# Layer 1 of a two-group transformer trunk: the prompts' output projection and FFN moved between the latents' attention tiles

### What does this kernel compute?

```python
# layer 1 (odd): windowed GQA, 16 heads, 2 kv heads, head dim 64, a sink logit for each head
h = rmsnorm(x, g_mix_norm[1]) * (1 + sc1) + sh1
q, k, v = split(h @ w_in_o)                    # latents: rotary on q and k
# prompts: dense attention over their own 256 tokens
# latents: keys within +-128 tokens, and 512 cached context keys, in one softmax
x = x + g1 * (attention @ w_out_o)             # 1024 -> 1024
h = rmsnorm(x, g_ffn_norm[1]) * (1 + sc2) + sh2
gate, val = split(h @ w_up)                    # 1024 -> 2 * 2816
gate = depthwise_conv3(gate) + conv_b
x = x + g2 * ((silu(gate) * val) @ w_down)     # 2816 -> 1024
y = rmsnorm(x, g_final)
```

### What was edited?

The prompts' attention of layer 1 becomes a call of its own. The latents' call gets a `fill`: three callbacks that put extra work after a given tile's own on PE, ACT and DVE. From tile 7 it places the prompts' output projection (one of 8 output slabs each 3 tiles) with its norm, and from tile 42 the prompts' whole FFN up phase, two `jj` for each unit of 9 tiles. For that the attention gives up two accumulator banks (`one`), its last copies go to ScalarE (`evacuate`), the softmax denominator is inverted by DVE's reciprocal (before: Ln and Exp on ScalarE), the final product goes to GpSimd (`pool`), and Silu is made of Tanh on ScalarE and a further VectorE operation (`up_silu`). Two of the eight down slabs of the prompts run ahead of the latents' output projection and six after it; the latents' up and down phases then follow alone. Layer 1's up weights are loaded twice, once for each group. In both layers the latents' output projection goes chunk by chunk, and the first chunk no longer waits for the last attention unit.

```diff
+        def norm_part_dve(N, c):
+            g = N.out0 + c
+            if g >= 3:
+                V.wait_ge(n_out.sem, g - 2)
+            V.tensor_tensor(tm[g % 3][:, 0:N.n], N.x(c), N.rs[:, 0:N.n], ALU.mult).then_inc(n_mul.sem, n_mul.one())
+        def norm_part_act(N, c, l, k, j, dst):
+            g = N.out0 + c
+            A.wait_ge(n_mul.sem, g + 1)
+            A.activation(dst[:, c, :], tm[g % 3][:, 0:N.n], AF.Identity, bias=mod_sh(l, k, c, j),
+                         scale=gm[l][k][:, c, j:j + 1]).then_inc(n_out.sem, n_out.one())
         def norm_apply(N, l, k, j, dst):
-            n = N.n
             V.wait_ge(n_rs.sem, N.ready)
             N.out0 = n_out.n
             for c in range(8):
-                g = N.out0 + c
-                if g >= 3:
-                    V.wait_ge(n_out.sem, g - 2)
-                V.tensor_tensor(tm[g % 3][:, 0:n], N.x(c), N.rs[:, 0:n], ALU.mult).then_inc(n_mul.sem, n_mul.one())
-                A.wait_ge(n_mul.sem, g + 1)
-                A.activation(dst[:, c, :], tm[g % 3][:, 0:n], AF.Identity, bias=mod_sh(l, k, c, j),
-                             scale=gm[l][k][:, c, j:j + 1]).then_inc(n_out.sem, n_out.one())
+                norm_part_dve(N, c)
+                norm_part_act(N, c, l, k, j, dst)
...
-                un["acc"] = [hold(4 + 2 * (u % 2) + half, readers=2, told=False) for half in range(2)]
+                un["acc"] = [hold((4 if un.get("one") else 4 + 2 * (u % 2)) + half, readers=2, told=False) for half in range(2)]
...
+                    if fill is not None:
+                        fill[0](t)
...
+                def evacuate(u):
+                    a1, w = units[u]["acc"][1], units[u]["w"]
+                    A.wait_ge(hp_pv.sem, base_pv + units[u]["t0"] + len(units[u]["tiles"]))
+                    if u >= 2:
+                        A.wait_ge(hp_fin.sem, base_fin + u - 1)
+                    s1 = units[u]["sink"][1]
+                    A.copy(ot[u % 2][64:128, 0:w], banks[a1.b][64:128, 0:w]).then_inc(a1.empty, 1)
+                    A.activation(rt[u % 2][64:128, 0:w], banks[a1.b][0:64, 0:w], AF.Identity, bias=esink[0:64, s1:s1 + 1]).then_inc(a1.empty, 1)
...
+                    if fill is not None and u >= 1 and ti == 2:
+                        evacuate(u - 1)
...
+                    e = G if un.get("pool") else V
+                    e.wait_ge(hp_rl.sem, base_rl + u + 1)
+                    e.tensor_tensor(un["out"], ot[u % 2][:, 0:w], rt[u % 2][:, 0:w], ALU.mult).then_inc(hp_fin.sem, hp_fin.one())
+                def recip(u):
+                    r_ = rt[u % 2]
+                    w = units[u]["w"]
+                    a1 = units[u]["acc"][1]
+                    V.wait_ge(a1.empty, a1.done)
+                    V.reciprocal(r_[:, 0:w], r_[:, 0:w]).then_inc(hp_rl.sem, hp_rl.one())
+                    scale_out(u)
...
+                        if fill is not None and u >= 1 and ti == 3:
+                            recip(u - 1)
...
-            work = [(m, ch, hold(ring(5))) for m in range(8) for ch in chunks]
+            work = [(m, ch, hold(ring(5))) for ch in chunks for m in range(8)]
...
-                dwork = [(m, ch, hold(ring(5))) for ch in chunks for m in range(8)]
+                dwork = [(m, ch, hold(ring(5))) for ch in chunks for m in ms]
...
+        pair_attention(units, True)
+        mem.free("QcP", "KcP", "VcP")
+        units = []
...
+        hop = [hold(6) for m in range(8)]
+        NP2 = Norm(lambda c: xTp[:, c, :], TP, bank=7)
+        NP2.add_parts(range(8))
+        p_base = ff_act.n
+        hgv = [(hold(6, by=ff_c2, at=p_base + j + 1), hold(7, by=ff_act, at=p_base + j + 1)) for j in range(NJ)]
+        p_acted = p_base + NJ
+        OP0, FF0 = 7, 45
...
+        def op_pe(m, part):
+            h = hop[m]
+            if part == 0:
+                room(h)
+                if m == 0:
+                    T.wait_ge(ld_wouto.sem, ld_wouto.n)
+                    T.wait_ge(hp_fin.sem, p_fin)
+            for kc in range(4 * part, 4 * part + 4):
+                ins = T.matmul(banks[h.b], wouto[:, kc, m * 128:(m + 1) * 128], OTp[:, kc, :], start=(kc == 0), stop=(kc == 7))
+            if part == 1:
+                ins.then_inc(h.full, 1)
+        def op_dve(m):
+            h = hop[m]
+            V.wait_ge(h.full, h.at)
+            V.scalar_tensor_tensor(xTp[:, m, :], banks[h.b], mod_gate(1, 0, m, 0), xTp[:, m, :], ALU.mult, ALU.add).then_inc(h.empty, 1)
+        def op_act(m):
+            A.wait_ge(hop[m].empty, hop[m].done)
+            square_part(NP2, m)
...
+        def up_pe(j, what, part):
+            q, h = NJ + j, hgv[j][what]
+            if part == 0:
+                T.wait_ge(ld_up[q % 4].sem, 16 * (q // 4 + 1))
+                room(h)
+            for kc in range(4 * part, 4 * part + 4):
+                if j == 0 and what == 0:
+                    T.wait_ge(n_out.sem, NP2.out0 + kc + 1)
+                ins = T.matmul(banks[h.b], wup[q % 4][:, kc, 128 * what:128 * what + 128], h2p[:, kc, :], start=(kc == 0), stop=(kc == 7))
+            if part == 1:
+                ins.then_inc(h.full, 1)
+        def up_c1(j):
+            hg = hgv[j][0]
+            A.wait_ge(hg.full, hg.at)
+            if j >= 4:
+                A.wait_ge(ff_act.sem, p_base + j - 3)
+            A.activation(ct[j % 4][:], banks[hg.b], AF.Identity, bias=cb1[:, j:j + 1], scale=cw1[:, j, 1:2]).then_inc(ff_c1.sem, ff_c1.one())
+        def up_left(j):
+            c_ = ct[j % 4][:].rearrange("p (s t) -> p s t", s=2)
+            g_ = banks[hgv[j][0].b].rearrange("p (s t) -> p s t", s=2)
+            V.wait_ge(ff_c1.sem, p_base + j + 1)
+            V.scalar_tensor_tensor(c_[:, :, 1:SEQ], g_[:, :, 0:SEQ - 1], cw1[:, j, 0:1], c_[:, :, 1:SEQ], ALU.mult, ALU.add
+                                   ).then_inc(ff_c3.sem, ff_c3.one())
+        def up_right(j):
+            c_ = ct[j % 4][:].rearrange("p (s t) -> p s t", s=2)
+            g_ = banks[hgv[j][0].b].rearrange("p (s t) -> p s t", s=2)
+            V.wait_ge(ff_c3.sem, j + 1)
+            V.scalar_tensor_tensor(c_[:, :, 0:SEQ - 1], g_[:, :, 1:SEQ], cw1[:, j, 2:3], c_[:, :, 0:SEQ - 1], ALU.mult, ALU.add
+                                   ).then_inc(ff_c2.sem, ff_c2.one())
+        def up_tanh(j):
+            A.wait_ge(ff_c2.sem, p_base + j + 1)
+            if j >= 2:
+                A.wait_ge(ff_act.sem, p_base + j - 1)
+            A.activation(th[j % 2][:], ct[j % 4][:], AF.Tanh, scale=0.5).then_inc(ff_silu.sem, ff_silu.one())
+        def up_silu(j):
+            V.wait_ge(ff_silu.sem, p_base + j + 1)
+            V.scalar_tensor_tensor(th[j % 2][:], th[j % 2][:], 1.0, ct[j % 4][:], ALU.add, ALU.mult).then_inc(ff_s.sem, ff_s.one())
+        def up_mult(j):
+            hv = hgv[j][1]
+            V.wait_ge(hv.full, hv.at)
+            V.wait_ge(ff_s.sem, j + 1)
+            V.scalar_tensor_tensor(actP[:, j, :], banks[hv.b], 0.5, th[j % 2][:], ALU.mult, ALU.mult).then_inc(ff_act.sem, ff_act.one())
+        def up_next(j):
+            G.wait_ge(hgv[j][1].full, hgv[j][1].at)
+            up_load(NJ + j + 4)
...
+        def fill_pe(t):
+            m, r = divmod(t - OP0, 3)
+            if 0 <= m < 8 and r < 2:
+                op_pe(m, r)
+            if 1 <= m <= 8 and r == 2:
+                sum_part(NP2, m - 1)
+            j, ti = 2 * ((t - FF0) // 9), (t - FF0) % 9
+            if t == FF0 - 3:
+                up_pe(0, 0, 0)
+                up_pe(0, 0, 1)
+            if t >= FF0:
+                for jj, what, part in {0: [(j + 1, 0, 0)], 1: [(j + 1, 0, 1)], 2: [(j, 1, 0), (j, 1, 1)], 4: [(j + 2, 0, 0)],
+                                       5: [(j + 2, 0, 1)], 7: [(j + 1, 1, 0)], 8: [(j + 1, 1, 1)]}.get(ti, ()):
+                    if jj < NJ:
+                        up_pe(jj, what, part)
+        def fill_act(t):
+            m, r = divmod(t - OP0 - 1, 3)
+            if 0 <= m < 8 and r == 2:
+                op_act(m)
+            if t == OP0 + 27:
+                norm_rstd(NP2)
+            if OP0 + 29 <= t < OP0 + 33:
+                norm_part_act(NP2, 2 * (t - OP0 - 29), 1, 1, 0, h2p)
+                norm_part_act(NP2, 2 * (t - OP0 - 29) + 1, 1, 1, 0, h2p)
+            j, ti = 2 * ((t - FF0) // 9), (t - FF0) % 9
+            if t == FF0 - 2:
+                up_c1(0)
+            if t == FF0:
+                up_tanh(0)
+            if t >= FF0:
+                if ti == 1:
+                    up_c1(j + 1)
+                if ti == 4:
+                    up_tanh(j + 1)
+                if ti == 5 and j + 2 < NJ:
+                    up_c1(j + 2)
+                if ti == 8 and j + 2 < NJ:
+                    up_tanh(j + 2)
+        def fill_dve(t):
+            m, r = divmod(t - OP0, 3)
+            if 0 <= m < 8 and r == 1:
+                op_dve(m)
+            if OP0 + 28 <= t < OP0 + 32:
+                if t == OP0 + 28:
+                    V.wait_ge(n_rs.sem, NP2.ready)
+                norm_part_dve(NP2, 2 * (t - OP0 - 28))
```

(106 more changed lines are left out.)

55 lines of the change are left out of this document (32 added, 23 removed).

### Where does the old version spend its time?

How to read it: one execution, slowest core, us unless ns; L and a number is a source line. 1 busy time by engine, 2 the same in 40 slices (tenths; PEclk the granted TensorE clock), 3 DMA queues, 4 the chain that set the end, 5 groups by cost and what they waited for, 6 DMA issues and landing times.

```text
span 1457.2 us, 24793 instructions; the slowest of 8 cores (1441.7 to 1457.2 us)
## 1 busy us (share of the span) xinstructions
PE 1269.5 (87%) x7479; PEld 624.3 (43%) x7479; DVE 704.0 (48%) x1257; ACT 795.9 (55%) x1308; POOL 80.1 (5%) x145
## 2 busy tenths in 40 slices
PE   2745788779999999799999999989699898999996
PEld 1323344332222333345555555545233355666542
DVE  0435556455332233357656631157755548666422
ACT  2534456658999999765333321174777637444221
POOL 1040010000000000010111000000000000110000
PEclk9975777679999999989999999999655599999998
DMA  9995332205000000094888453650000001994002
GB/s 181 214 164 98 94 45 73 88 29 94 1 1 1 1 1 1 1 157 71 147 144 140 80 93 61 98 102 1 1 1 2 1 1 22 166 165 69 1 36 81
DMA packets 28587, 99.38 MB, mean 68 GB/s; under 512 B 4720, under 2 KB 8208, under 8 KB 27184
## 3 DMA queue, kind: packets, MB, share of 16 engines
q0 software_dynamic: 19568, 74.76, 31.2%
q1 hardware_dynamic: 8896, 23.02, 5.1%
HBM read 165.37 MB, written 5.83 MB: 117 GB/s over the span
## 4 chain that ended last, share of the span: by engine, by line
PE 77%; DVE 7%; DMA 6%; issue 5%; ACT 3%; POOL 1%; DVEq 0%; ACTq 0%; SPq 0%; POOLq 0%
PE ps L1521 24%; PE ps L786 13%; PE ps L1601 12%; PE ps L798 12%; PE ps L978 4%; PE ps L1064 4%; DMA wkv<-w_kv 3%; DMA xTs<-xc 2%; PE ps L423 2%; ACT pt L824 1%; PE ps L1701 1%; DMA wm<-w_mod 1%; PE ps L1035 1%; POOL sqw L542 1%; PE ps L341 1%
## 5 line engine op out<-in xcount | busy, mean ns | idle before, releaser
L824 ACT ACTIVATE pt<-ps 128x772 bf16<-128x772 f32 (+7 forms) x496 | 352.8, 741 | 83.1 <-PE ps L798 75.3
L1521 PE MATMUL ps<-h2s,wup 128*128 128x387 bf16 (+3 forms) x1408 | 200.4, 300 | 0.0
L1536 ACT ACTIVATE ct<-ps,consts 128x512 f32<-128x512 f32 (+2 forms) x132 | 88.3, 671 | 186.8 <-PE ps L1521 162.2
L1521 PE MATMUL ps<-h2p,wup 128*128 128x512 bf16 x704 | 163.3, 385 | 6.0 <-ACT h2p L463 2.5
L1521 PEld LDWEIGHTS ps<-h2s,wup 128*128 128x128 bf16 x1408 | 135.6, 97 | 59.2
L1561 DVE SCALAR_TENSOR_TENSOR ct<-ps,consts,ct 128x510 f32<-128x510 f32 (+3 forms) x132 | 81.4, 617 | 100.5 <-ACT ct L1536 99.0
L857 DVE COPY rt<-ps 64x386 f32<-64x386 f32 (+1 forms) x24 | 14.5, 605 | 199.1 <-PE ps L786 199.1
L1521 PEld LDWEIGHTS ps<-h2p,wup 128*128 128x128 bf16 x704 | 68.9, 99 | 86.8 <-issue 13.4
L1601 PE MATMUL ps<-actT,wdn 128*128 128x386 bf16 (+1 forms) x528 | 99.2, 343 | 0.0
L1564 DVE SCALAR_TENSOR_TENSOR ct<-ps,consts,ct 128x510 f32<-128x510 f32 (+3 forms) x132 | 81.5, 618 | 14.5 <-DVE ct L1561 0.9
L798 PE MATMUL ps<-QbT,KbT 96*128 96x386 bf16 x320 | 77.9, 324 | 12.0 <-issue 6.6
(11 more groups left out here) (226 smaller groups left out, 1696.0 us busy)
## 6 DMA issues: line engine op xcount, KB each, us to landing
wup<-w_up_r POOLq DMA_DIRECT2D x44, 512.0 KB, 7.3
wmx<-w_mod POOLq DMA_DIRECT2D x24, 512.0 KB, 6.8
wm<-w_mod POOLq DMA_DIRECT2D x19, 512.0 KB, 7.8
wdn<-w_down_r POOLq DMA_DIRECT2D x8, 704.0 KB, 8.0
wdx<-w_down_r POOLq DMA_DIRECT2D x8, 704.0 KB, 19.1
woute<-w_out_e POOLq DMA_DIRECT2D x2, 2048.0 KB, 20.8
xTs<-xc SPq DMA_DIRECT2D x2, 1544.0 KB, 25.8
w<-w_mod POOLq DMA_DIRECT2D x5, 512.0 KB, 27.3
```

The source lines that it names most:

```text
L824: A.activation(pt[t % 6][:nk, :, a:b], ps[:nk, h.b:h.b + 2, a:b], AF.Exp, scale=un["scale"]).then_inc(h.empty, 1)
L1521: ins = T.matmul(banks[h.b][:, 0:c1 - c0], wup[q % 4][:, kc, w0:w0 + 128], U["h"][:, kc, c0:c1], start=(kc == 0), stop=(kc == 7))
L1536: A.activation(ct[i % 4][:, 0:v1 - v0], banks[hg.b][:, s_:s_ + v1 - v0], AF.Identity, bias=cb[:, jj:jj + 1], scale=cw[:, jj, 1:2]).then_in ...
```

### How fast was the old version?

| | before |
|---|---|
| time, median of 3 | 1457.31 us |
| the three times | 1452.15, 1457.31, 1576.58 us |
| the profiled execution | 1458.22 us |
| span of its slowest core (core 2) | 1457.2 us |
| spans of the cores | 1441.7 to 1457.2 us |
| PE busy | 1269.5 us, 87% |
| ACT busy | 795.9 us, 55% |
| DVE busy | 704.0 us, 48% |
| POOL busy | 80.1 us, 5% |
| POOL DMA issues of `wup` | 44 of 512 KB, 7.3 us to landing |

### Faster or slower?

New time over old: 0.987, so faster.

The changed kernel takes 1434.12 us (median of 4, 1432.42 to 1435.33) against 1457.48 us (median of 4); the ratio is 0.987, with a 95% interval of 0.984 to 0.990. It is faster, by 1.0 to 1.6%. One of the four executions of the kernel before, at 1576.58 us, was in a slower state, in which the cores of a die run at a lower clock, and is left out of the ratio.

The account below looks back on a forecast made before the run. TensorE was taken to bind, at half clock in layer 1's latents' attention and full clock in the up phase. Removing 111 us and adding 76 nets 35 less, so 1422; predicted 1420 us, 8 times in 10 between 1388 and 1465.

Parts of the forecast that it names:

- 76 us added in the attention: Layer 1's latents' attention: 193 us with the prompts' work in place of 120, plus 3 us between the two attention calls.
- 111 removed elsewhere: Work leaving the end: projection 17 us, up matmuls 75, wait for wup 5.9, norm gap 9, and some 5 in layer 0.
- TensorE at half clock binds the attention.: Layer 1's latents' attention: TensorE was taken as the binding engine, 28.9 of 30 us busy at a granted clock of 0.50.
- The filled attention, 193 us where 120 stood: Layer 1's latents' attention: eleven units at 13 us make 143 us, the five before them 50, at full clock.
- the seam: Between layer 1's two attention calls, now separate: 3 us added.
- The 106 us that were to go behind the attention: After layer 1's attention: projection and norm sums 17 us, prompts' up matmuls 75, wait for wup 5.9, norm gap 9 leave.
- the weights' wait: The wait for wup, the up phase's weights, behind layer 1's attention: 5.9 us were to go.
- the norm gap: Between layer 1's output projection and up phase: about 9 us were to go.
- Splitting the down phase is neutral.: Layer 1's down phase, prompts' slabs apart from the latents': claimed to cost or gain nothing.
- Some 5 us in layer 0, where its projection no longer waits for the last unit.: Layer 0's output projection: some 5 us saved by no longer waiting for the last attention unit.
- The strongest way to slower: Layer 1's filled attention: clock stays at 0.5, TensorE needs about 285 us instead of 193, kernel about 1510; slower by over 2%: 0.17.
- The other doubt, the rate of the weights: Latents' up phase in layer 1: weights must come twice as fast per item, near the 141 GB/s seen.

### Why was the prediction right on the direction and 14 us too hopeful?

The forecast was 1420 us (1388 to 1465), by 76 us added in the attention and 111 removed elsewhere. The kernel took 1434.1. The gain of 1.3% is also less than the forecast thought most likely: it gave faster by over 2% a chance of 0.58, and within 2% one of 0.25.

**The main cause of the gain.** In the kernel before, the latents' attention ran at a granted TensorE clock of 0.50 and in hand-offs between engines, 0.83 us a tile. The change puts 416 matmuls of 512 columns of the prompts' projection and up phase into it, the clock goes to 1.00 in the filled units (0.92 in the mean of the latents' attention), and the attention then holds 89 us of further matmuls (213,000 columns at 2.4 GHz) for 70.7 us more in that stretch, while 89.3 us go behind it. With the very same instructions, but the prompts' work written behind the attention, the clock stayed at 0.50 in the attention and the kernel took 1525.6 us, 1.051 times the kernel before; with it between the tiles the ratio is 0.987. So it is the place among the tiles that pays, and not the new sharing out over the engines, which alone makes the attention 20 us longer. (Some 53 of the 74 us lost by that variant come behind the attention, where the prompts' work runs by itself with one bank each for gate and value, so the two ratios don't measure the place alone.) The Trainium skill (TensorE: Matmul & The Clock Gate, Part 1) says that "the default state is throttled, and activity releases the throttle"; the runs agree so far, 0.50 without the added matmuls and 1.00 with them, but at 0.50 the profile has TensorE busy for 28.7 of 30 us, and that did not release it.

**"TensorE at half clock binds the attention."** Half right, and only until the clock rises. At 0.50 one added matmul, 0.21 us, made a tile 1.00 us long where it had been 0.83, so TensorE did bind. But two unread matmuls of 128 rows by 257 columns added to each tile of the kernel before brought the clock to 1.00 on all cores, and the attention still took 7.5 us longer, not less. One a tile left the clock going between 0.50 and 1.00; in stretches at 1.00 a tile took 0.83 us, as before at 0.50, with TensorE busy for 16.65 of 20 us. The gain of the clock is room, and it is only had by filling it with work that is needed. What holds the 0.83 us at full clock, presumably the hand-offs between the engines, was not isolated, and a tile at full clock without an added matmul was not seen.

**The filled attention, 193 us where 120 stood, with 3 for the seam.** Close, but partly by luck. The stretch grew by 70.7 us where I had 76, and two misses made up for each other. From first to last value matmul, the five units that carry the projection and its norm took 62 us where I had 50, and the eleven behind them, with two slabs of the up phase in each, 124.5 where I had 143. That is 187 us for 122.5 before, and the rest of the stretch, the seam, grew by 6 us where I had 3. A filled unit took 11.5 us against my 13, which were 10 of TensorE and 3 of waiting: TensorE was busy for all 11.5 us, VectorE for 9.5, and they hardly waited. The first five were held up around the norm, where TensorE was busy for 14.1 of 22 us at a mean clock of 0.69. The reciprocal took 1.76 us (1.7 forecast).

**The 106 us that were to go behind the attention** (17 for the projection, 75 for the up matmuls, 5.9 for the weights' wait, 9 for the norm gap). This is the step that failed: 89.3 went. The matmuls did leave: TensorE's busy time there fell from 270.6 to 177.2 us, by 93.4. (The rows give 15.6 us for the projection, 8 groups at 1.73 and their sums, and not 17.) The norm gap went too; of its 9 us the profile counts some 4 as idle and the rest as busy, since the first eight up matmuls came 0.7 us apart, as the norm's output did. What the forecast had wrong is the other idle time: TensorE's idle time as a whole rose, from 24.2 to 28.4 us. First, the 5.9 us of the weights' wait were misread. That is the length of the transfer of `wup` in the chain; TensorE itself stood idle for 0 to 2.4 us of it, by core, so no more than that could be won, and on core 7 it is 2.6 us in the changed kernel. Second, new stops came. The prompts' final scaling on VectorE (5.4 us) went ahead of the latents' up phase, which took 84.2 us on core 7 and 82.3 on core 0; with the scaling moved behind it and the items in plain order it took 77.5 on core 0, all waits at its head were gone, and the kernel took 0.983 of the kernel before (0.981 to 0.985; the changed kernel 0.984 to 0.990, so it is the stretch that shows it). The down phase waited 2.4 us for its first operand, and ScalarE now loads its table for the last norm at the very end, 1.3 us. And the norms' sums waited 7.9 us for their squares, where they had waited 3.2; this was read from the trace and not tried.

**"Splitting the down phase is neutral."** A term put at nothing, and it is not nothing. The prompts' two and six down slabs each end in a drain, product, update, square and sum one after another, in which TensorE stood idle for 1.58 and 1.56 us on core 7. The kernel before had one such drain, at the end of its down phase, and the changed one has that as well. So some 3 us of the 7.9 are the price of the split.

**"Some 5 us in layer 0, where its projection no longer waits for the last unit."** Wrong in sign: the stretch from layer 0's attention to layer 1's took 2.6 us more. The early chunk starts 6 us sooner, but VectorE is then busy with the prompts' norm, TensorE waits 8.8 us for the first square after a burst of 24 matmuls, and it begins the rest at a granted 0.50. With the order of the projection and its one wait both put back, all cores took 365.8 to 366.2 us where the changed kernel took 368.6 to 369.3. With the order alone put back it was still 369 on five cores of eight and 366 on three, so the early start costs, and the order may have a part: the early start alone was not put back. In the whole time, 0.9858 of the kernel before against 0.987, this is within the noise.

**The strongest way to slower, the clock at 0.5 in the filled attention.** It did not come about: the granted clock was 1.00 on all 8 cores from 1100 to 1215 us, in ten of the eleven filled units. The other doubt, the rate of the weights, did not either: they came at 131 GB/s in the latents' up phase, and behind its head TensorE waited for them for 0.6 us at most.

**The sum.** Misses of 17 us behind the attention and 8 in layer 0, less 5 in the attention, leave a gain of 16 us by stretches. The measured 23 has 7 us more. In the profiled execution of before two cores came late out of the unchanged first part, and I had taken that for the kernel's own time; on other chips the kernel before took 1450 to 1451 us. So 7 of the 23 us are no merit of the change as far as the profiles show, and the forecast's 35 stand against 16.

### What carries over to other kernels?

Where a stage runs at half clock, first ask what a tile would take at full clock: unread matmuls between the tiles tell it in one run, with their own time in it, and here the answer was "about as long as before, but with room for more than half as many columns again". Work that is moved into such a stage must be needed work from a TensorE-bound stage, and its own gaps (norms, the first weights, a final scaling on the engine that feeds the next stage) have to be followed to where they land, since here TensorE's idle time behind the attention rose by 4 us where it was to fall. A DMA piece in the chain was the length of a transfer, 5.9 us; what could be won was the time that TensorE itself stood idle for it, at most 2.4, which the list of waits gives. Each further piece that the down phase was cut into cost a drain of 1.6 us at its end. An earlier start of a matmul stage was worth nothing where its results could not be taken away: after the burst and the idle stretch the clock was at 0.50 as well.

### What I had not expected of the hardware

One added matmul a tile was dearer than two: 1465.9 us against 1455.9, since the clock fell back to 0.50 again and again. On core 6 forty tiles in a row ran at 0.50 with TensorE busy for 39.99 of 40 us.

A product on GpSimd stretches VectorE's mask multiplies that run beside it. The timeline of GpSimd, and then that of VectorE, both core 7 (start us, us, engine, line, operation):

```profile
1150.94 1.12 POOL L865 TENSOR_TENSOR OTs<-ot,rt 128x257 bf16<-128x257 f32 x1 [2.10 <-DVE rt L872]
```

```profile
1151.38 0.88 DVE L886 TENSOR_TENSOR pt<-pt,band 110x366 bf16<-110x366 bf16 x1
```

The 366-wide mask took 0.88 us there, and 0.35 in the kernel before. In the changed kernel five of the sixteen 440-wide masks of core 7 ran beside such a product and took 0.92 us each, and the other eleven took 0.38. GpSimd took 1.0 us in the mean for a product that took VectorE 0.43, and 0.73 with the prompts' work behind the attention, where only the 146- and 220-wide masks ran beside it. The Trainium skill (SBUF — State Buffer, Who interferes with whom) says that a VectorE instruction with two SBUF inputs contends with a GpSimd instruction that reads SBUF; these rows agree. It seems to have cost nothing here, as TensorE was busy throughout a filled unit; no run tried the product on VectorE.
